# Expert parts moved from a projection to a recurrence, and a head norm split in two

## The chip, the cores and the metric

The kernel runs on one core of a Trainium2 chip. The metric is the device time of one execution in microseconds (us), the median of three runs. The engines are PE (matrix products), PEld (PE's weight loads, which overlap its products), DVE (vector), ACT (scalar functions), POOL (here mostly the issue of gathers) and SP (issue of other transfers). PE's clock has two levels, 1.2 and 2.4 GHz; the profile gives the granted clock as a share of the higher one.

## The reference

One decoder layer with two token mixers, on 1024 prompt tokens and 32 sample tokens (8 sequences of 4):

```python
n1  = rms_norm(x) * (1 + scale1) + shift1          # shift, scale, gate from c ("modulation")
h   = n1 @ w_in                                     # the projection: q|f|i|g, attention q|k|v, gates
o_a = hgrn(h)      # gated linear recurrence, 4 heads, state 128x128
#   per head: S = diag(f) S + k v ;  o = q S ;  then RMS norm of o over the head, * weight, * silu(g)
o_b = dilated_window_attention(h)
x  += gate1 * (sigmoid(gA) * (o_a @ w_a) + sigmoid(gB) * (o_b @ w_b)) @ w_out
x  += gate2 * PEER(n2)   # 8 heads, 16 experts picked of 16384 for each token and head:
#   sum over picks of  softmax(score) * gelu(n2 . u[pick]) * v[pick]
```

## The kernel before, in words

The tokens are worked off in two halves. The first half holds prompt tokens 0 to 511 (buffer names end in `_p`), the second prompt tokens 512 to 1023 and the 32 sample tokens (`_q`). Each half goes through norm, projection, recurrence, attention, merge, branches, output and the expert queries, each a phase with a barrier behind it.

**Expert parts.** PEER is cut into parts. One part gathers 2 x 128 expert rows of 8 KB on POOL's queue into one slot of a ring of five (`uv_ring`, L2899; parts 33 to 125 have `uv_more` besides, which is there in the second projection only), forms two dot products per row on DVE (L2987, 128x1024), a chain of small functions on ACT (L3017 to L3030), and four matrix products on PE (L3060, `expert_acc`). A slot comes free when the products are done. For every 16 parts DVE also does twelve steps of picking (L2915 to L2954: top 16 of the scores, their indices and weights). Parts of the first half's tokens are put beside the phases of the second half; those left at part 257 follow by themselves at the end (`experts_rest`).

How many parts stand beside a phase is decided when the program is written out. Each phase calls `beside.pe(us)`, `beside.dve(us)` and so on with the planned cost of its own step. The class `Beside` adds `us * much * rate` to what is due on that engine and writes out whole parts as they fall due. `much` is the phase's entry in the table `PACE`. The same table sets how the turns of the modulation are spread beside the first half's projection.

**The recurrence** (`hgrn_phase`, L957) works in tiles of 128 tokens (four chunks of 32), four of them in each half, and a sample tile in the second. For tile n+1 ACT's `gates_in` takes the sigmoid of the loaded gate (L1103), DVE's `forgets` (L1186 to L1190) makes the key and ACT its logarithm, DVE sums the logarithms, ACT takes four exponentials, and DVE's `scaled` (L1218 to L1221) multiplies them by key and query; the last product, `e_k`, signals `scaled_done`. PE's `turn_keys` then transposes the keys (L1302) and makes the scores (L1308). DVE copies both out (L1238 `k_rows`, L1239 `attn`; L1264 and L1265 for the sample tile), and PE goes on with `state_update` (L1291) and the outputs `o_out` (L1331), chunk by chunk with DVE's new state (L1248; L1276 for the sample tile).

At a tile's end comes the head norm: ACT squares the output (L1149), PE sums the squares with a matrix of ones (L1339), ACT takes the root (L1151), and DVE the reciprocal (L1225), output times weight times reciprocal (L1226) and times the gate (L1228). These steps borrow buffers of the next tile's gates: the square lies in `key`, root and reciprocal in `forget`, and the normed output in `logf`. Hence `gates_in(n + 1)` waits for the norm of tile n-1, and the Square waits for `scaled(n + 1)`.

SP issues a tile's loads (`load_raw`), near the end of the tile two before.

Of the kernel before, what the change touches and what calls it, by code (L numbers as in the profile page):

```python
# [14 lines left out]
P = 128  # L15
# [940 lines left out]
def hgrn_phase(nc, ph, span, beside, const, x, consts, dram, state, bounds, head_w, o_a, new_state_p, new_state_s):  # L956
# [13 lines left out]
    nil = sb("nil", [CHUNK, BLOCK], mybir.dt.bfloat16)  # L970
    square, root, rstd = key, forget, forget
    normed = logf
    reset = sb("chunk_reset", [P, P])
# [22 lines left out]
    scaled_done, pe_turned, rows_copied, updates_done = sem("scaled_done"), sem("k_turned_done"), sem("k_rows_copied"), sem("updates_done")  # L996
    chunk_done, state_done, squares, sums_done, roots_done = sem("o_chunk_done"), sem("state_done"), sem("o_squares"), sem("o_sums_done"), sem("o_roots_done")
    tile_done, s_row, update_s, s_ones = sem("o_tile_done"), sem("s_row_ready"), sem("s_update_done"), sem("s_ones_ready")
    state_stored, final_stored = [sem("state_stored0"), sem("state_stored1")], sem("p_state_stored")
# [12 lines left out]
    def _(sp):  # L1012
# [38 lines left out]
        for n, w, at in tiles:  # L1051
            if n:
                load_rows(n + 1)
            beside.sp(cost(n) * (0.2 if w == S_TOK else 0.4))
            if w == S_TOK:
                for b in range(DEC_B):
                    sp.wait_ge(s_row, b + 1)
                    sp.dma_start(st_out[:, b * HEADS:(b + 1) * HEADS, :], state_out[:, b % 2]).then_inc(state_stored[b % 2], 16)
                    beside.sp(cost(n) * 0.075)
            else:  # L1060
                for c in range(N_CH):
                    beside.sp(cost(n) * 0.1)
            load_raw(n + 2)
            beside.sp(cost(n) * 0.2)
            beside.gap("sp", 1)
# [23 lines left out]
    def _(act):  # L1089
# [7 lines left out]
        def gates_in(n):  # L1097
            if n >= N:
                return
            s, w = n % 2, tiles[n][1]  # L1100
            act.wait_ge(raw_in[s], 32 * (n // 2 + 1))
            at_least(act, tile_done, n - 1)
            nc.scalar.activation(forget[:, :, 0:w], f_raw[:, s, :, 0:w], ACT.Sigmoid).then_inc(sig_done, 1)  # L1103

        def silus(n):
            s, w = n % 2, tiles[n][1]
            act.wait_ge(row_in[s], 32 * (n // 2 + 1))
            order.link(nc.scalar.activation(g_in[:, s, :, 0:w], g_in[:, s, :, 0:w], ACT.Silu))

# [19 lines left out]
        logs(0)  # L1129
        exps(0)  # L1130
        beside.gap("act", 1)
        for n, w, at in tiles:
            gates_in(n + 1)
            beside.act(cost(n) * (0.2 if w == S_TOK else 0.4))
            if w == S_TOK:
                silus(n)
                for b in range(DEC_B):
                    beside.act(cost(n) * 0.075)
            else:
                logs(n + 1)  # L1140
# [10 lines left out]
            nc.scalar.activation(root[:, :, 0:w], sums[:, :, 0:w], ACT.Sqrt, bias=const["eps"][:, :],  # L1151
                                 scale=1.0 / DH).then_inc(roots_done, 1)
# [4 lines left out]
    def _(dve):  # L1157
# [50 lines left out]
        def scaled(n):  # L1208
# [24 lines left out]
        sums_of_logs(0)  # L1233
        scaled(0)
        for n, w, at in span.full:
            s = n % 2
            dve.wait_ge(pe_turned, n + 1)
            nc.vector.tensor_copy(k_rows[:], turned[:])  # L1238
            nc.vector.copy_predicated(attn[:], causal[:], scores[:].rearrange("p (h t) -> p h t", h=HEADS)).then_inc(rows_copied, 1)  # L1239
            forgets(n + 1)  # L1240
            beside.dve(cost(n) * 0.4)
            for c in range(N_CH):
# [11 lines left out]
                if c == 3:  # L1254
                    scaled(n + 1)
                beside.dve(cost(n) * 0.1)
            head_norm(n, s, P)
            beside.dve(cost(n) * 0.2)

        if span.samples:  # L1260
            n = N_P
            s = n % 2
            dve.wait_ge(pe_turned, n + 1)
            nc.vector.tensor_copy(k_rows[0:S_TOK], turned[0:S_TOK])  # L1264
            nc.vector.copy_predicated(attn_s[:], causal_s[:], scores[0:S_TOK, 0:HEADS * S_TOK].rearrange("p (h t) -> p h t", h=HEADS)).then_inc(rows_copied, 1)  # L1265
            beside.dve(cost(n) * 0.2)
# [3 lines left out]
            for b in range(DEC_B):  # L1270
# [8 lines left out]
                ins.then_inc(s_row, 1)  # L1279
                beside.dve(cost(n) * 0.075)  # L1280
            head_norm(n, s, S_TOK)
            beside.dve(cost(n) * 0.2)

    @block.tensor
    def _(pe):
# [28 lines left out]
        for n, w, at in span.full:  # L1314
# [11 lines left out]
            for c in range(N_CH):  # L1326
# [12 lines left out]
            nc.tensor.matmul(sums[:].rearrange("p h t -> p (h t)"), ones[:], square[:].rearrange("p h t -> p (h t)"),  # L1339
                             start=True, stop=True).then_inc(sums_done, 1)  # L1340
            turn_keys(n + 1)
            beside.pe(cost(n) * 0.2)
            beside.gap("pe", 1)

        if span.samples:
# [22 lines left out]
            for h in range(HEADS):  # L1368
                ins = nc.tensor.matmul(sums[:, h, 0:S_TOK], ones[:], square[:, h, 0:S_TOK], start=True, stop=True)
            ins.then_inc(sums_done, 1)  # L1370
# [1329 lines left out]
PART_SLOTS = 5  # L2700
MORE_FROM, MORE_TO = 33, 125
LEAD = 2
# [364 lines left out]
def experts_rest(nc, ph, experts, begin):  # L3067
# [27 lines left out]
    def _(pe):  # L3095
# [4 lines left out]
SPANS = (Span("_p", 0, 512, ((0, 512),), 512, False, True), Span("_q", 512, 544, ((0, 272), (272, 272)), 512, True, False))  # L3100
PACE = {norm_phase: 1.2, project_phase: 1.8, hgrn_phase: 1.5, attention_phase: 1.7, merge_phase: 1.25, branch_phase: 1.2, out_phase: 1.2,
        query_phase: 1.18}
# [220 lines left out]
```

## Time and profile before

| what | value |
|---|---|
| median of three runs (lowest, highest) | 4460.46 us (4442.94, 4477.84) |
| the profiled execution | 4468.66 us |
| its span, mean granted clock | 4466.9 us, 0.843 |
| first half's projection, recurrence | 60 to 395 us, 395 to 520 us |
| second half's projection | 1104 to 1820 us |
| second half's recurrence: start, four full tiles, sample tile | 1820 to 1862, 1862 to 1998, 1998 to 2078 us |
| the rest of the expert parts | 3042 to 4467 us |

A stretch is read by the engine whose busy time comes nearest to its length, and by which engine waits for which. Busy time of PE is modelled at the ends of its products. A wait is put down to the work that released it last. A record of DVE's dots is followed by a second one that reads the accumulator, so two records stand for one dot product there.

### The profile page before, as it was taken

The numbers are of one execution on the slowest core, as the hardware profiler recorded it, in microseconds if no ns is written. First come the engines' busy times: TensorE is split into PE (matmuls) and PEld (weight loads), VectorE is DVE, ScalarE is ACT, GpSimd is POOL, SyncE is SP. The second block draws the span as 40 slices with busy tenths as digits, with TensorE's granted clock in tenths as the row PEclk, the third lists the DMA queues.
The fourth block names the chain that finished last, engine by engine and source line by source line (L and its number), as shares of the span: only waits on it lengthen the run. The fifth ranks groups of instructions, "written<-read, shape, count | busy, mean of one in ns | idle before, by whom it ended". The sixth has DMA issues, their size and how long they took to land. (4 is left out here: it accounts for less than half of the span.)

```text
span 4466.9 us, 46777 instructions
## 1 busy us (share of the span) xinstructions
PE 3256.5 (73%) x14243; PEld 1720.6 (39%) x14243; DVE 2619.4 (59%) x6566; ACT 1959.2 (44%) x6698; POOL 1485.1 (33%) x1175
## 2 busy tenths in 40 slices
PE   6998878784999999676755677986555555555556
PEld 4677665642543346344432454652111111111111
DVE  2362534476557755594646636656766766766774
ACT  2122331145467744573543224544545545545554
POOL 4543102353332333221212112324444444444443
PEclk8998889887999999776887888987777867767778
DMA  6533244399999999886999988988999999999998
GB/s 258 197 137 125 78 143 173 114 361 355 393 381 361 369 382 374 288 304 222 376 320 361 373 290 298 368 341 352 421 405 421 418 400 418 414 400 418 415 407 331
DMA packets 313374, 1447.75 MB, mean 324 GB/s; under 512 B 42913, under 2 KB 104257, under 8 KB 164770
## 3 DMA queue, kind: packets, MB, share of 16 engines
q0 software_dynamic: 152064, 1107.36, 62.2%
q1 hardware_dynamic: 146690, 330.19, 20.9%
q10 hardware_dynamic: 14368, 7.21, 0.6%
q8 instruction: 113, 1.85, 0.2%
q14 instruction: 139, 1.14, 0.1%
HBM read 1377.25 MB, written 74.57 MB: 325 GB/s over the span
## 5 line engine op out<-in xcount | busy, mean ns | idle before, releaser
L2899 POOL DMA_INDIRECT uv_ring<-in_peer_uv,pick_idx x1024 | 1144.8, 1118 | 2270.6 <-PE expert_acc L3060 1939.2
L3060 PE MATMUL expert_acc<-uv_ring,diag 128*64 128x512 f32 x3968 | 1259.7, 771 | 690.9 <-ACT diag L3030 629.7
L2987 DVE SCALAR_TENSOR_TENSOR uv_ring<-uv_ring,n_pairs 128x1024 f32<-128x1024 f32 x1024 | 1245.2, 1229 | 667.2 <-DMA uv_ring<-in_peer_uv,pick_idx 635.0
L3060 PEld LDWEIGHTS expert_acc<-uv_ring,diag 128*64 128x64 f32 x3968 | 295.6, 164 | 1537.6 <-ACT diag L3030 977.7
L3017 ACT ACTIVATE gelu_cube<-dots_now 128x2 f32<-128x2 f32 x528 | 106.6, 202 | 929.4 <-DVE uv_ring L2987 861.8
L3025 ACT ACTIVATE pick_weight<-gelu_tanh,pick_share 128x1 f32<-128x1 f32 x1056 | 353.5, 382 | 17.5
L3030 ACT ACTIVATE diag<-half_pattern,pick_weight 128x64 f32<-128x64 f32 x1024 | 302.3, 342 | 16.7
L950 PE MATMUL h_acc_q<-in_w_all_q,n_all_q 128*128 128x512 f32 x640 | 285.5, 599 | 0.4 <-issue 0.3
L3020 ACT ACTIVATE gelu_tanh<-gelu_cube,dots_now 128x1 f32<-128x1 f32 x1056 | 255.4, 289 | 16.3
L3022 ACT ACTIVATE pick_share<-dots_now,pick_prob 128x1 f32<-128x1 f32 x1056 | 247.1, 281 | 0.0
L947 PE MATMUL h_acc_q<-n_all_q,in_w_all_q 128*128 128x272 f32 x896 | 218.5, 400 | 9.9 <-DMA in_w_all_q<-in_w_in 9.9
L947 PEld LDWEIGHTS h_acc_q<-n_all_q,in_w_all_q 128*128 128x128 f32 x896 | 168.4, 192 | 76.6 <-issue 32.4
L950 PEld LDWEIGHTS h_acc_q<-in_w_all_q,n_all_q 128*128 128x128 f32 x640 | 118.4, 190 | 163.3 <-issue 163.1
L3018 ACT ACTIVATE gelu_cube<-gelu_cube,gelu_a 128x2 f32<-128x2 f32 x528 | 157.2, 298 | 17.2
L2443 PE MATMUL peer_q_acc_q<-n_all_q,wq_raw_q 128*128 128x272 f32 x512 | 132.9, 422 | 17.6 <-DMA wq_raw_q<-in_peer_wq 16.2
L890 ACT COPY h_stage_q<-h_acc_q 128x272 f32<-128x272 f32 (+2 forms) x76 | 32.0, 422 | 253.4 <-PE h_acc_q L947 157.7
L147 POOL TENSOR_TENSOR in_w_lo_p<-in_w_p,in_w_hi_p 128x2048 fp32r<-128x2048 f32 x30 | 137.7, 4590 | 2.4
L950 PE MATMUL h_acc_p<-in_w_lo_p,n_hi_p 128*128 128x512 f32 x320 | 127.6, 399 | 10.5 <-DVE h_stage_p L924 10.5
L950 PE MATMUL h_acc_p<-in_w_hi_p,n_hi_p 128*128 128x512 f32 x320 | 126.5, 395 | 0.0
L950 PE MATMUL h_acc_p<-in_w_hi_p,n_lo_p 128*128 128x512 f32 x320 | 126.4, 395 | 0.0
L2443 PEld LDWEIGHTS peer_q_acc_q<-n_all_q,wq_raw_q 128*128 128x128 f32 x512 | 104.0, 206 | 41.7 <-DMA wq_raw_q<-in_peer_wq 16.5
L146 POOL CAST in_w_hi_p<-in_w_p 128x2048 fp32r<-128x2048 f32 x30 | 56.9, 1897 | 188.9 <-DMA in_w_p<-in_w_in 188.9
(458 smaller groups left out, 4820.3 us busy)
## 6 DMA issues: line engine op xcount, KB each, us to landing
in_w_p<-in_w_in SPq DMA_DIRECT2D x34, 1024.0 KB, 7.3
in_w_all_q<-in_w_in SPq DMA_DIRECT2D x17, 2048.0 KB
ada_w<-in_w_ada SPq DMA_DIRECT2D x10, 2048.0 KB, 8.3
uv_ring<-in_peer_uv,pick_idx POOLq DMA_INDIRECT x1024
past_keys_q<-in_past_keys SPq DMA_DIRECT2D x16, 1024.0 KB
past_rows_q<-in_past_values SPq DMA_DIRECT2D x16, 1024.0 KB
score_pair<-scores SPq DMA_DIRECT2D x66, 128.0 KB
wq_raw_p<-in_peer_wq SPq DMA_DIRECT2D x16, 512.0 KB, 5.6
```

Source lines behind the costliest of these rows:

```text
L147: pool.tensor_tensor(self.lo[b][:, c], self.raw[:, half], self.hi[b][:, c].bitcast(F32), ALU.subtract).then_inc(self.split_done, 1)
L947: ins = nc.tensor.matmul(acc[:, s, 0:k], w_part[b][:, c, at * P:(at + 1) * P], n_part[:, c, t0:t0 + k], start=start, stop=stop)
L950: ins = nc.tensor.matmul(acc[0:k, s, 0:WB], n_part[:, c, at * P:at * P + k], w_part[b][:, c, :], start=start, stop=stop)
L2443: ins = nc.tensor.matmul(acc[:, v % SLOTS, 0:n], w_part[:, u % 2, c, :], n_part[:, c, t0:t0 + n], start=(c == 0 and e == 0), stop=(c == DC ...
L2899: pool.indirect_dma_start(self.rows_of(part, s), None, self.x["peer_uv"][0], bass.IndirectOffsetOnAxis(ap=self.idx[:, q % 2, s, k:k + 1], ...
L2987: ins = dve.scalar_tensor_tensor(out=row, in0=row, scalar=1.0, in1=self.n2[:, tile % 2, s if tile < LAST_TILE else 0, :], op0=ALU.mult, op ...
L3018: link(act.activation(self.cube[:], self.cube[:], ACT.Identity, bias=self.const["gelu_a"][:], scale=GELU_B))
L3020: act.activation(self.tanh[:, s:s + 1], self.cube[:, s:s + 1], ACT.Tanh, scale=dots[:, s:s + 1])
L3022: ins = act.activation(self.share[:, s:s + 1], dots[:, s:s + 1], ACT.Copy, scale=self.prob[:, q % 2, k, s:s + 1])
L3025: ins = act.activation(self.weight[:, s:s + 1], self.tanh[:, s:s + 1], ACT.Identity, bias=self.share[:, s:s + 1], scale=self.share[:, s:s ...
L3030: ins = act.activation(self.diag[:, part % DIAGS, s, 0:pattern.shape[1]], pattern[:], ACT.Copy, scale=self.weight[:, s:s + 1])
L3060: ins = pe.matmul(self.acc[s * 64:(s + 1) * 64, c, :], self.diag[:, part % DIAGS, s, :], rows, start=first, stop=last)
```

## The change

It does two things. The table of paces makes room for 36 parts in place of 28 beside the second recurrence and for 91 in place of 99 beside the second projection; the extra slot's last part is 117 in place of 125. And the head norm is split. The squares now lie in `e_q` and the root in `e_k` of the same tile, which nothing else needs any more at that time. DVE first writes output times weight times gate to `o_a` (`leave`, which frees the output's bank), then does the copies of the next tile (`rows`), and then takes the reciprocal in place and multiplies `o_a` by it. PE does `turn_keys(n + 1)` ahead of the sums. Because the gates' buffers are no longer borrowed, ACT takes the sigmoid of tile n+2 after the exponentials of tile n+1, and DVE does `forgets(n + 2)` behind `scaled(n + 1)`; SP issues the loads of tile n+2 at the start of tile n.

```diff
-    square, root, rstd = key, forget, forget
-    normed = logf
+    square, root = e_q, e_k
@@ SP
             if n:
                 load_rows(n + 1)
+            load_raw(n + 2)
             beside.sp(cost(n) * (0.2 if w == S_TOK else 0.4))
...
-            load_raw(n + 2)
@@ ACT
             act.wait_ge(raw_in[s], 32 * (n // 2 + 1))
-            at_least(act, tile_done, n - 1)
...
         exps(0)
+        gates_in(1)
         beside.gap("act", 1)
         for n, w, at in tiles:
-            gates_in(n + 1)
...
                 exps(n + 1)
+                gates_in(n + 2)
                 silus(n)
...
-            act.wait_ge(scaled_done, min(n + 2, N))
             act.wait_ge(chunk_done, (n + 1) * N_CH)
-            nc.scalar.activation(square[:, :, 0:w], out[:, :, 0:w], ACT.Square).then_inc(squares, 1)
+            nc.scalar.activation(square[n % 2][:, :, 0:w], out[:, :, 0:w], ACT.Square).then_inc(squares, 1)
@@ DVE
+        def leave(n, s, w):
+            dve.wait_ge(squares, n + 1)
+            dve.wait_ge(silu_done, n + 1)
+            nc.vector.scalar_tensor_tensor(out=o_a[:, :, n * P:n * P + w], in0=out[:, :, 0:w], scalar=head_w[:, 0:1],
+                                           in1=g_in[:, s, :, 0:w], op0=ALU.mult, op1=ALU.mult).then_inc(tile_done, 1)
+
         def head_norm(n, s, w):
+            rstd = root[s][:, :, 0:w]
             dve.wait_ge(roots_done, n + 1)
-            link(nc.vector.reciprocal(rstd[:, :, 0:w], root[:, :, 0:w]))
-            link(nc.vector.scalar_tensor_tensor(out=normed[:, :, 0:w], in0=out[:, :, 0:w], scalar=head_w[:, 0:1],
-                                                in1=rstd[:, :, 0:w], op0=ALU.mult, op1=ALU.mult))
-            nc.vector.tensor_tensor(o_a[:, :, n * P:n * P + w], normed[:, :, 0:w], g_in[:, s, :, 0:w], ALU.mult).then_inc(tile_done, 1)
+            link(nc.vector.reciprocal(rstd, rstd))
+            dve.wait_ge(tile_done, n + 1)
+            nc.vector.tensor_tensor(o_a[:, :, n * P:n * P + w], o_a[:, :, n * P:n * P + w], rstd, ALU.mult)
+
+        def rows(n):
...
+            dve.wait_ge(pe_turned, n + 1)
+            nc.vector.tensor_copy(k_rows[0:w], turned[0:w])
+            nc.vector.copy_predicated(into[:], which[:], got.rearrange("p (h t) -> p h t", h=HEADS)).then_inc(rows_copied, 1)
...
         scaled(0)
+        forgets(1)
+        rows(0)
         for n, w, at in span.full:
             s = n % 2
-            dve.wait_ge(pe_turned, n + 1)
-            nc.vector.tensor_copy(k_rows[:], turned[:])
-            nc.vector.copy_predicated(attn[:], causal[:], scores[:].rearrange("p (h t) -> p h t", h=HEADS)).then_inc(rows_copied, 1)
-            forgets(n + 1)
             beside.dve(cost(n) * 0.4)
...
                     scaled(n + 1)
+                    forgets(n + 2)
                 beside.dve(cost(n) * 0.1)
+            leave(n, s, P)
+            rows(n + 1)
             head_norm(n, s, P)
             beside.dve(cost(n) * 0.2)
@@ PE
+            turn_keys(n + 1)
             pe.wait_ge(squares, n + 1)
             at_least(pe, roots_done, n)
...
-            turn_keys(n + 1)
@@ the tables
-MORE_FROM, MORE_TO = 33, 125
+MORE_FROM, MORE_TO = 33, 117
-PACE = {norm_phase: 1.2, project_phase: 1.8, hgrn_phase: 1.5, ...
+PACE = {norm_phase: 1.2, project_phase: 1.66, hgrn_phase: 1.93, ...
```

Two places show how the order moves. The first is DVE at the end of a full tile of the second half's recurrence. Before, with the reciprocal (L1225) ahead of the copies of the next tile (L1238, L1239) and a part's dots on either side:

```order
L2987 SCALAR_TENSOR_TENSOR uv_ring,dots_now<-uv_ring,n_pairs 128x1024 x2
L1225 RECIPROCAL forget_q<-forget_q 128x512
L1226 SCALAR_TENSOR_TENSOR logf_q<-o_out_q,hgrn_head_w,forget_q 128x512
L1228 TENSOR_TENSOR o_a_q<-logf_q,g_in_q 128x4x128
L2987 SCALAR_TENSOR_TENSOR uv_ring,dots_now<-uv_ring,n_pairs 128x1024 x2
L1238 COPY k_rows_q<-k_turned_q 128x512
L1239 COPY_PREDICATED attn_q<-chunk_causal_q,a_scores_q 128x512
```

Of the change, from the last step of `scaled` on:

```order
L1220 TENSOR_TENSOR e_k_q<-e_k_q,key_q 128x512
L1185 TENSOR_SCALAR forget_q<-forget_q,hgrn_bounds 128x128 x4
L1189 TENSOR_SCALAR key_q<-forget_q 128x512
L1225 SCALAR_TENSOR_TENSOR o_a_q<-o_out_q,hgrn_head_w,g_in_q 128x4x128
L1241 COPY k_rows_q<-k_turned_q 128x512
L1242 COPY_PREDICATED attn_q<-chunk_causal_q,a_scores_q 128x512
L1231 RECIPROCAL e_k_q<-e_k_q 128x512
L1233 TENSOR_TENSOR o_a_q<-o_a_q,e_k_q 128x4x128
L3000 SCALAR_TENSOR_TENSOR uv_ring,dots_now<-uv_ring,n_pairs 128x1024 x6
```

The copies now stand ahead of the reciprocal, `forgets` of the tile after next stands in front of them, and three parts' dots follow the norm where a part stood on either side of it.

The second is PE at the same place, before:

```order
L1331 MATMUL o_out_q<-cum_q,hgrn_state 128x32 x8
L3060 MATMUL expert_acc<-uv_ring,diag 64x512 x4
L1339 MATMUL o_sums_q<-key_q,ones 128x512
L1302 MATMUL k_turned_q<-ident,cum_end_q 128x128 x4
L1308 MATMUL a_scores_q<-cum_mid_q,e_k_q 128x128 x4
L3060 MATMUL expert_acc<-uv_ring,diag 64x512 x4
L1291 MATMUL state_update_q<-v_in_q,k_rows_q 128x128 x8
```

and of the change:

```order
L3073 MATMUL expert_acc<-uv_ring,diag 64x512 x4
L1315 MATMUL k_turned_q<-ident,cum_end_q 128x128 x4
L1321 MATMUL a_scores_q<-cum_mid_q,e_k_q 128x128 x4
L1353 MATMUL o_sums_q<-cum_mid_q,ones 128x512
L3073 MATMUL expert_acc<-uv_ring,diag 64x512 x4
L1304 MATMUL state_update_q<-v_in_q,k_rows_q 128x128 x8
L3073 MATMUL expert_acc<-uv_ring,diag 64x512 x8
```

The sums of the squares moved behind the turning of the next tile's keys and its scores. The number of a line of the experts is 13 higher in the changed kernel (L2987 is L3000, L3060 is L3073).

By the order of DVE's dots, the second recurrence holds 2 parts in its start, 19 in its full tiles and 7 in its sample tile before, and 2, 24 and 10 after; the tiles' steps of the pick go from 15 to 16, those of the sample tile from 7 to 10.

## Rows read from the trace of the kernel before

**Rows 1.** the head of the page

```profile
span 4466.9 us, 46777 instructions
```

**Rows 2.** busy time of each engine (instructions), clock, DMA share and GB/s by stretch

```profile
core 0: us, PE busy (x) PEld busy (x) DVE busy (x) ACT busy (x) POOL busy (x), PEclk, DMA share, GB/s
60.00:395.00 335.00, 315.34 (x1392) 242.57 (x1392) 114.46 (x272) 55.85 (x252) 180.95 (x56) 0.97 0.50 185
395.00:520.00 125.00, 107.92 (x540) 90.20 (x540) 73.67 (x193) 52.22 (x65) 12.89 (x4) 0.78 0.21 62
1104.00:1820.00 716.00, 707.75 (x2968) 354.87 (x2968) 409.66 (x1190) 387.16 (x1366) 211.74 (x196) 1.00 0.96 372
1820.00:1862.00 42.00, 13.02 (x50) 7.54 (x52) 21.70 (x56) 16.97 (x41) 10.49 (x6) 0.61 0.78 271
1862.00:1998.00 136.00, 106.56 (x473) 60.09 (x470) 124.53 (x353) 96.35 (x245) 37.75 (x37) 0.73 0.83 301
1998.00:2078.00 80.00, 56.62 (x212) 35.64 (x209) 46.18 (x121) 26.32 (x81) 12.62 (x14) 0.62 0.60 214
3042.00:4467.00 1425.00, 799.25 (x2184) 176.53 (x2184) 966.82 (x2376) 724.66 (x2784) 619.50 (x538) 0.76 0.99 405
```

**Rows 3.** waits in the second projection: engine, line, releaser; us in total, times, longest

```profile
PE h_acc_q L947 <- DMA in_w_all_q<-in_w_in: 9.9, 1, 9.9
...
DVE uv_ring L2987 <- DMA uv_ring<-in_peer_uv,pick_idx: 164.2, 76, 10.8
```

**Rows 4.** three of these stretches, PE and PEld for expert parts alone (L3060)

```profile
1104.00:1820.00 716.00, 188.68 (x792) 49.26 (x792) 1.00 0.96 372
1862.00:1998.00 136.00, 52.98 (x150) 12.57 (x146) 0.73 0.83 301
1998.00:2078.00 80.00, 23.70 (x56) 5.09 (x56) 0.62 0.60 214
```

**Rows 5.** DVE's dots alone (L2987), in the recurrence's full tiles

```profile
1862.00:1998.00 136.00, 43.07 (x74) 0.73 0.83 301
```

**Rows 6.** waits of PE and DVE in the full tiles, then DVE with the sample

```profile
PE state_update_q L1291 <- DVE attn_q L1239: 20.4, 3, 7.5
...
DVE hgrn_state L1248 <- PE o_out_q L1331: 7.2, 5, 2.6
...
DVE state_out_q L1276 <- PE state_update_q L1363: 32.0, 8, 18.9
```

**Rows 7.** a group of DVE's pick, full tiles: xcount | busy us, mean ns | idle

```profile
L2926 DVE MAX8 top_val<-cand 128x8 f32<-128x256 f32 x3 | 1.3, 428 | 0.1
```

**Rows 8.** DVE in time at the end of a full tile

```profile
start us, us, engine line op out<-in xcount [idle before <-releaser]
...
1888.38 3.35 DVE L1225 RECIPROCAL forget_q<-forget_q 128x512 f32<-128x512 f32 x1
...
1893.16 1.22 DVE L2987 SCALAR_TENSOR_TENSOR uv_ring<-uv_ring,n_pairs 128x1024 f32<-128x1024 f32 x1
...
1896.57 0.71 DVE L1239 COPY_PREDICATED attn_q<-chunk_causal_q,a_scores_q 128x512 f32<-128x512 int32 x1
```

**Rows 9.** the first expert matmuls of the sample tile, in time

```profile
2007.81 3.68 PE L3060 MATMUL expert_acc<-uv_ring,diag 128*64 128x512 f32 x8 [7.21 <-DVE attn_s_q L1265]
```

**Rows 10.** ACT's wait for a tile's loads in the second half's recurrence

```profile
ACT forget_q L1103 <- DMA q_in_q<-h_t: 15.8, 1, 15.8
```

**Rows 11.** the end of a tile in the first half in time, and PE's waits there

```profile
442.50 0.69 DVE L1221 TENSOR_TENSOR e_k_p<-e_k_p,key_p 128x512 f32<-128x512 f32 x1
443.27 0.60 ACT L1149 ACTIVATE key_p<-o_out_p 128x512 f32<-128x512 f32 x1 [3.41 <-DVE e_k_p L1221]
...
443.92 2.08 PE L1339 MATMUL o_sums_p<-key_p,ones 128*128 128x512 f32 x2 [2.78 <-ACT key_p L1149]
...
PE o_sums_p L1339 <- ACT key_p L1149: 9.4, 4, 2.9
...
PE state_update_p L1291 <- DVE attn_p L1239: 1.4, 1, 1.4
```

More of the change, by code:

```diff
@@ L997, in hgrn_phase @@
     chunk_done, state_done, squares, sums_done, roots_done = sem("o_chunk_done"), sem("state_done"), sem("o_squares"), sem("o_sums_done"), sem("o_roots_done")
+    silu_done = sem("silu_done")
     tile_done, s_row, update_s, s_ones = sem("o_tile_done"), sem("s_row_ready"), sem("s_update_done"), sem("s_ones_ready")
@@ L1107, in silus @@
             act.wait_ge(row_in[s], 32 * (n // 2 + 1))
-            order.link(nc.scalar.activation(g_in[:, s, :, 0:w], g_in[:, s, :, 0:w], ACT.Silu))
+            nc.scalar.activation(g_in[:, s, :, 0:w], g_in[:, s, :, 0:w], ACT.Silu).then_inc(silu_done, 1)
         def logs(n):
@@ L1146, in _ @@
                     beside.act(cost(n) * 0.1)
-            act.wait_ge(scaled_done, min(n + 2, N))
             act.wait_ge(chunk_done, (n + 1) * N_CH)
-            nc.scalar.activation(square[:, :, 0:w], out[:, :, 0:w], ACT.Square).then_inc(squares, 1)
+            nc.scalar.activation(square[n % 2][:, :, 0:w], out[:, :, 0:w], ACT.Square).then_inc(squares, 1)
             act.wait_ge(sums_done, n + 1)
-            nc.scalar.activation(root[:, :, 0:w], sums[:, :, 0:w], ACT.Sqrt, bias=const["eps"][:, :],
+            nc.scalar.activation(root[n % 2][:, :, 0:w], sums[:, :, 0:w], ACT.Sqrt, bias=const["eps"][:, :],
                                  scale=1.0 / DH).then_inc(roots_done, 1)
@@ L1221, in scaled @@
             nc.vector.tensor_tensor(e_k[s][:, :, 0:w], e_k[s][:, :, 0:w], key[:, :, 0:w], ALU.mult).then_inc(scaled_done, 1)
+        def leave(n, s, w):
[3 more added lines that the diff above has]
+                                           in1=g_in[:, s, :, 0:w], op0=ALU.mult, op1=ALU.mult).then_inc(tile_done, 1)
         def head_norm(n, s, w):
+            rstd = root[s][:, :, 0:w]
             dve.wait_ge(roots_done, n + 1)
-            link(nc.vector.reciprocal(rstd[:, :, 0:w], root[:, :, 0:w]))
-            link(nc.vector.scalar_tensor_tensor(out=normed[:, :, 0:w], in0=out[:, :, 0:w], scalar=head_w[:, 0:1],
-                                                in1=rstd[:, :, 0:w], op0=ALU.mult, op1=ALU.mult))
-            nc.vector.tensor_tensor(o_a[:, :, n * P:n * P + w], normed[:, :, 0:w], g_in[:, s, :, 0:w], ALU.mult).then_inc(tile_done, 1)
+            link(nc.vector.reciprocal(rstd, rstd))
+            dve.wait_ge(tile_done, n + 1)
+            nc.vector.tensor_tensor(o_a[:, :, n * P:n * P + w], o_a[:, :, n * P:n * P + w], rstd, ALU.mult)
+        def rows(n):
+            if n >= N:
+                return
+            w = tiles[n][1]
+            into, which, got = (attn, causal, scores[:]) if n < N_P else (attn_s, causal_s, scores[0:S_TOK, 0:HEADS * S_TOK])
+            dve.wait_ge(pe_turned, n + 1)
+            nc.vector.tensor_copy(k_rows[0:w], turned[0:w])
+            nc.vector.copy_predicated(into[:], which[:], got.rearrange("p (h t) -> p h t", h=HEADS)).then_inc(rows_copied, 1)
         forgets(0)
@@ L1262, in _ @@
             s = n % 2
-            dve.wait_ge(pe_turned, n + 1)
-            nc.vector.tensor_copy(k_rows[0:S_TOK], turned[0:S_TOK])
-            nc.vector.copy_predicated(attn_s[:], causal_s[:], scores[0:S_TOK, 0:HEADS * S_TOK].rearrange("p (h t) -> p h t", h=HEADS)).then_inc(rows_copied, 1)
             beside.dve(cost(n) * 0.2)
@@ L1280, in _ @@
                 beside.dve(cost(n) * 0.075)
+            leave(n, s, S_TOK)
             head_norm(n, s, S_TOK)
@@ L1336, in _ @@
                 beside.pe(cost(n) * 0.1)
+            turn_keys(n + 1)
             pe.wait_ge(squares, n + 1)
             at_least(pe, roots_done, n)
-            nc.tensor.matmul(sums[:].rearrange("p h t -> p (h t)"), ones[:], square[:].rearrange("p h t -> p (h t)"),
+            nc.tensor.matmul(sums[:].rearrange("p h t -> p (h t)"), ones[:], square[s][:].rearrange("p h t -> p (h t)"),
                              start=True, stop=True).then_inc(sums_done, 1)
-            turn_keys(n + 1)
             beside.pe(cost(n) * 0.2)
@@ L1368, in _ @@
             for h in range(HEADS):
-                ins = nc.tensor.matmul(sums[:, h, 0:S_TOK], ones[:], square[:, h, 0:S_TOK], start=True, stop=True)
+                ins = nc.tensor.matmul(sums[:, h, 0:S_TOK], ones[:], square[s][:, h, 0:S_TOK], start=True, stop=True)
             ins.then_inc(sums_done, 1)
```

2 lines of the change are left out of this document (1 added, 1 removed).

## The prediction

> **What bounds the kernel now.** I read the table of stretches first, then the waits, then single instructions. One profiled execution gives all durations: its own time is 4468.66 us for a span of 4466.9 us [rows 1], 8.2 us above the median of the three runs shown (4460.46). The three lie 35 us apart, so about 1% (44.6 us) is what a measurement of this kernel can tell from no change.
>
> The table of stretches [rows 2] shows four kinds of work. In the second half's projection (1104 to 1820) PE is busy 707.75 of 716 us at a clock of 1.00, and the DMA engines 0.96 of the time. In the four full tiles of the recurrence (1862 to 1998; the 42 us ahead of them are its start) DVE is busiest, 124.53 of 136 us, with PE at 106.56 and the DMA at 0.83. In the sample tile (1998 to 2078) nothing is full: PE 56.62 and DVE 46.18 of 80 us. In the rest of the expert parts (3042 to the end) the DMA is at 0.99. So the projection is PE's, the tiles are DVE's, the sample tile belongs to a chain of waits, and the end to the DMA. Because the same 271 parts stay in the DMA's stretch, the change can only move work between the projection and the recurrence. The order of both kernels agrees from the 156th part on.
>
> The waits bear this out. Across the projection PE waits 9.9 us for a transfer, once, and DVE waits 164.2 us for gathers [rows 3], which nobody on PE feels. In the tiles PE waits 20.4 us, three times, for DVE's copy_predicated, and DVE waits only 7.2 us for PE [rows 6].
>
> **1. Eight parts leave the projection.** A part's matmuls cost PE 188.68 us / 99 parts = 1.906 us there (792 records, 8 to a part) [rows 4]. Since PE has 8.25 us of idle time in 716, each part taken out should shorten it by that: 8 x 1.906 = **-15.2 us**. DVE, ACT and POOL lose work too, but are no bound there: DVE is busy 409.66 us [rows 2].
>
> I put that against the other reading, that the gathers set the pace. In the stretch where they do, 271 parts take 1425 us, 5.26 us each [rows 2]; 8 of them would be 42.1 us. The projection's 99 parts at that price would be 521 us of 716; what fills the rest of the DMA share are its weights. I stay with PE, whose row shows no room, while DMA's is 0.96 at 372 GB/s against 405 GB/s in the last stretch.
>
> The Trainium skill ("Perfetto Trace Analysis", section Identifying the Most-Contended Engine) speaks against this: matmul busy share is not a good measure of PE's nearness to its limit, and the busy share of weight loads and the use of HBM should be taken. By it PE would stand at 354.87 / 716 = 50% here, the DMA would be the bound, and the first term would be -42.1 us; the rows on waits, with PE held up once for 9.9 us, do not agree with it.
>
> **2. Eight parts join the recurrence.** By the order, the recurrence's start keeps 2 parts, its tiles go from 19 to 24, and its sample tile from 7 to 10.
>
> Tiles: a part's dots cost DVE 43.07 us / 18.5 parts = 2.33 us (74 records, 4 to a part) [rows 5]; five are 11.6 us. One more of the pick's steps comes along (16 for 15): between almost nothing and some 3 us, if it is the one with the 0.43 us maximum [rows 7] and five passes of that size; I take 2. DVE's work becomes 138.1 us. It had 11.5 us idle. If all of it is filled, the tiles take 138.1 (+2.1); if none, 149.6 (+13.6). PE would have 106.56 + 5 x 2.83 (52.98 us / 18.75 parts [rows 4]) = 120.7 us, within either. The DMA moves 301 GB/s x 136 us = 40.9 MB there; five parts of 2.13 MB (405 GB/s for 5.26 us) make it 51.6 MB, 127 us at 405 GB/s: hidden, but with less room than now.
>
> What decides between the ends is the parted norm. Before, the copy of k_rows stands behind the norm and its neighbours: the reciprocal starts at 1888.38 and copy_predicated ends at 1897.28 [rows 8], and PE's state_update waits for it. After, `leave` (one pass) and the two copies come ahead of the reciprocal, so state_update starts earlier by roughly the reciprocal, one multiply and the dots that stood between (3.35 + 0.69 + 2 x 1.15), 6 to 7 us a tile. The 20.4 us of PE's waits go; but PE was not the bound. What DVE gains is part of its 7.2 us of waits for o_out, whose matmuls follow state_update. DVE's passes per tile stay three in number, of the same sizes. Late next is the reciprocal's own chain: sums now stand behind turn_keys on PE, so the square root comes later by one turn_keys, with parts between on DVE to cover it. Without parts there it would show as DVE idle of 1 to 2 us a tile. I take **+8 us**, between the ends.
>
> Sample tile: three parts cost PE 3 x 23.70 / 7 = 10.2 us at the low clock of that stretch (0.62) [rows 2, 4]. There PE waited 7.21 us for the sample's copy_predicated [rows 9], behind the last tile's reciprocal; that order is turned round, so most of it goes. DVE has 32.0 us of waits for PE's state_update [rows 6], which hides its three dots and three pick steps. If the 7.21 us pay for the parts fully and the idle takes the rest: -5; if nothing hides: +10.2. I take **+4 us**.
>
> Start: `forgets(1)` now stands ahead of the first copies of k_rows. It waits for the second tile's sigmoid and its loads; the first such wait was 15.8 us on ACT [rows 10]. PE is busy 13.02 of 42 us there [rows 2], so a few us are covered: 0, at worst +4. Moved with it on the queues: SP issues the loads of tile n+2 at the start of tile n, ahead of its expert turns; ACT's next sigmoid stands mid-tile and waits for that load. Behind it on ACT are the silu, the parts' ACT chain and the Square, for which PE's sums wait. A tile lasts 136 / 4 = 34 us and the sigmoid stands near its middle, so the load has about 17 us, little over the 15.8 us just named; I price it at 0 too and leave its end to the range.
>
> Sum of the recurrence: +12 us, from -3 to +28.
>
> **3. First half.** There the tiles have no parts, but the same code. PE's sums wait for ACT's Square 9.4 us in four waits [rows 11]. The Square waited for e_k (442.50 to 443.19) although its input was there; sums start at 443.92. Now PE does turn_keys at the end of e_k, which starts 0.7 us sooner, and the copies no longer stand behind the reciprocal: 3 x 0.7 and most of the 1.4 us wait of state_update: **-3 us**, from 0 to -8 (all of the waits but the last tile's, which has no turn_keys).
>
> **4. Modulation.** The projection's pace also sets how the modulation's turns are spread through the first half's projection (60 to 395). The same turns lie there, with PE busy 315.34 of 335 us [rows 2], on whichever matmuls they land between: **0**, from -2 to +2.
>
> Sum: -15.2 + 12 - 3 + 0 = -6.2 us, 4462.4 us against the profiled execution and **4454 us** against the median.
>
> **The rivals.**
> *The projection is the DMA's.* Then it loses 42.1 us: 12 - 42.1 - 3 = -33, 4427 us. For it: the DMA at 0.96. Against it: PE's lone 9.9 us wait and the clock of 1.00 throughout. 6%. This is the outcome by the rule of the Trainium skill named in part 1.
> *The recurrence takes the parts for nothing.* If earlier copies give DVE and the sample tile back all that the parts cost: -15.2 - 3 = -18, 4442 us. For it: 11.5 us of idle DVE, and 33.8 in the sample tile. Against it: DVE at 124.53 of 136 with 13.6 us more to do. 22%.
> *The recurrence is bound by the ring of five slots.* A slot comes free when PE has done its matmuls, and these stand behind PE's waits for DVE; DVE's dots wait for the gather into it. If that loop has no slack, each added part costs what a part costs there on average, 258 us / 28 = 9.2 us: 8 x 9.2 = 74, and 74 - 18 = +55, 4516 us, slower. It decides from 18.2 / 8 = 2.3 us a part, and is over 1% from (18.2 + 44.6) / 8 = 7.9 us. For it: the DMA at 0.83 already, and six parts a tile of 35 us leave 5.8 us for a gather of 5.26. Against it: the tiles show no DVE wait for a gather worth a row. 10%.
> *The parts don't move.* The order shows that they do: none.
>
> **How the numbers follow.** The forecast has 62%; the four make 100. The likeliest case gives 4454. The forecast's own bounds are -15.2 - 3 - 8 - 2 = -28 and -15.2 + 28 + 0 + 2 = +15, 4432 to 4475 us; a median of three runs that spread by 35 us adds some 8 to either side, and the second rival lies inside. So 4425 to 4484, which leaves out most of the third rival and the lower half of the first. Faster by over 1% means under 4416, which only the low half of the first rival reaches: 0.03. Slower by over 1% is over 4505: most of the third, 0.07. The rest, 0.90.
>
> **What would show it.** The projection should be some 701 us with PE still at 0.98 or more; if near 674, the DMA bounded it. The recurrence should take some 270 us for 258, with PE's wait for copy_predicated in the tiles at a few us for 20.4, DVE's idle under 10 us, no wait of DVE for gathers, and the sample tile some 84 us. The first half's recurrence should lose about 3 us. I am wrong if DVE waits for gathers inside the tiles, if ACT stalls at the sigmoid for a load, or if the last stretch does not take 1425 us.

## The result and the profile after

The changed kernel is slower: 4490.77 us (median of 7 runs, 4480.6 to 4499.51) against 4457.8 us, also a median of 7. The ratio is estimated from all runs: 1.0068 with a 95% interval of 1.0052 to 1.0084, so some 30 us. The predicted 4454 us and the range up to 4484 us missed it. The profiled execution of the changed kernel took 4480.6 us, 12 us more than that of before (4468.66): it is the fastest of its seven runs, and that of before took longer than five of its seven, so the two profiles show less than half of the loss.

The stretches of the changed kernel follow, in the columns of [rows 2], cut where the work of one phase ends: the two phases of the first half, then the second projection, the recurrence's start, its tiles and its sample tile.

```profile
core 0: us, PE busy (x) PEld busy (x) DVE busy (x) ACT busy (x) POOL busy (x), PEclk, DMA share, GB/s
60.60:380.20 319.60, 311.90 (x1392) 240.35 (x1392) 110.37 (x272) 55.06 (x252) 180.95 (x56) 0.99 0.51 187
380.20:507.20 127.00, 105.21 (x517) 88.90 (x518) 69.66 (x191) 51.24 (x64) 12.86 (x4) 0.75 0.24 76
1098.10:1795.70 697.60, 690.96 (x2904) 350.26 (x2904) 384.02 (x1126) 361.71 (x1281) 189.58 (x180) 1.00 0.93 357
1795.70:1819.50 23.80, 5.24 (x18) 1.55 (x17) 17.27 (x56) 14.17 (x31) 8.83 (x6) 0.71 0.85 302
1819.50:1985.70 166.20, 120.69 (x545) 62.89 (x546) 142.94 (x380) 111.06 (x305) 52.23 (x48) 0.76 0.88 333
1985.70:2064.90 79.20, 61.47 (x216) 37.04 (x216) 49.15 (x137) 25.87 (x88) 15.28 (x16) 0.59 0.73 266
```

The same cuts of the kernel before (recurrence's start, tiles, sample tile):

```profile
1817.80:1841.10 23.30, 7.13 (x25) 1.93 (x24) 14.38 (x44) 14.21 (x31) 10.49 (x6) 0.75 0.82 264
1841.10:1998.40 157.30, 114.73 (x507) 66.32 (x508) 132.21 (x365) 99.89 (x256) 37.85 (x38) 0.70 0.81 297
1998.40:2068.00 69.60, 48.65 (x188) 32.66 (x189) 36.95 (x101) 21.76 (x69) 10.42 (x11) 0.61 0.59 209
```

The projection fell from 713.2 to 697.6 us, with PE still at 0.99 of it. The recurrence grew from 250.2 to 269.2 us: 9 in the tiles, 10 in the sample tile. Up to there the changed kernel was 3 us ahead in these two profiles. The loss appears behind, in phases that the diff doesn't name. Merge, branches and output, before:

```profile
2356.20:2517.70 161.50, 79.49 (x975) 43.16 (x975) 100.79 (x255) 43.71 (x170) 32.58 (x31) 0.73 0.97 379
2517.70:2625.20 107.50, 81.07 (x322) 54.89 (x321) 45.36 (x112) 30.94 (x83) 16.16 (x15) 0.86 0.90 326
2625.20:2721.00 95.80, 88.90 (x387) 60.55 (x388) 44.25 (x113) 22.54 (x83) 15.24 (x16) 0.96 0.73 266
```

and after:

```profile
2339.40:2511.40 172.00, 83.59 (x977) 43.62 (x978) 102.81 (x262) 46.11 (x180) 34.06 (x32) 0.69 0.93 361
2511.40:2625.30 113.90, 86.51 (x325) 56.63 (x325) 43.09 (x108) 28.29 (x73) 15.12 (x14) 0.85 0.81 289
2625.30:2728.30 103.00, 90.67 (x386) 61.36 (x386) 46.50 (x117) 24.98 (x93) 17.09 (x18) 0.93 0.71 261
```

These three take 24.1 us more (388.9 for 364.8), at a lower DMA rate. The phases of the norm and the queries behind them took 322.0 us for 317.8, and the last stretch, the rest of the expert parts, kept its length (1428.4 us for 1428.1). The attention ahead of the three took 274.5 us for 288.2; with the order of before it took 270.9 to 288.6 us over the profiles of the kernels below, so this difference is not shown to be the change's.

The table has the stages of one profile of each main kernel, in us. A stage ends with the last record of its own work (the first projection counts from 60 us; the projections end with h_acc, the recurrence with the sample's new state, the attention with the sample scores, then summed_s, branch_acc and mix_acc). The recurrence includes its start. The ratio to the kernel before is of the timed runs, each time against runs of the kernel before on the same chip.

| kernel | ratio (95%) | proj. 1 | rec. 1 | proj. 2 | rec. 2 | att. | merge | branches | output |
|---|---|---|---|---|---|---|---|---|---|
| before | 1 | 327.8 | 125.3 | 713.2 | 250.2 | 288.2 | 161.5 | 107.5 | 95.8 |
| after | 1.0068 (1.0052 to 1.0084) | 320.2 | 127.0 | 697.6 | 269.2 | 274.5 | 172.0 | 113.9 | 103.0 |
| norm_only | 0.9991 (0.9975 to 1.0007) | 326.4 | 123.7 | 716.6 | 239.0 | 275.1 | 157.6 | 107.5 | 93.9 |
| paces_only | 1.0089 (1.0069 to 1.0110) | 321.3 | 121.6 | 702.4 | 276.9 | 280.2 | 170.6 | 116.1 | 102.3 |
| after_mod_before | 1.0090 (1.0070 to 1.0110) | 328.6 | 123.4 | 702.1 | 271.2 | 275.6 | 170.3 | 114.2 | 104.3 |
| before_mod_after | 0.9994 (0.9982 to 1.0005) | 320.4 | 126.7 | 716.7 | 248.6 | 281.7 | 156.5 | 108.6 | 95.8 |
| before_lag | 1.0080 (1.0065 to 1.0095) | 328.3 | 120.6 | 713.1 | 249.2 | 279.8 | 176.1 | 113.9 | 103.5 |
| after_no_lag | 0.9996 (0.9983 to 1.0010) | 321.5 | 121.7 | 698.9 | 273.7 | 279.2 | 160.7 | 107.4 | 96.0 |
| norm_and_mod | 0.9963 (0.9949 to 0.9977) | 320.2 | 124.5 | 714.1 | 241.1 | 270.9 | 160.1 | 107.7 | 94.5 |

### The profile page after: what moved, and what is told of

It reads as the page before. It is cut to its first block and busy times, and to the rows that moved or that the text cites. A ratio compares the mean times of both kernels' runs of the same rounds, so it can differ in the third digit from the quotient of the medians.

```text
span 4478.8 us, 46778 instructions
## 1 busy us (share of the span) xinstructions
PE 3274.8 (73%) x14243; PEld 1717.7 (38%) x14243; DVE 2615.4 (58%) x6566; ACT 1943.2 (43%) x6695; POOL 1471.0 (33%) x1175
## 3 DMA queue, kind: packets, MB, share of 16 engines
q10 hardware_dynamic: 14368, 7.21, 0.5%
## 5 line engine op out<-in xcount | busy, mean ns | idle before, releaser
L3073 PE MATMUL expert_acc<-uv_ring,diag 128*64 128x512 f32 x3976 | 1278.9, 780 | 692.5 <-ACT diag L3043 643.5
L3000 DVE SCALAR_TENSOR_TENSOR uv_ring<-uv_ring,n_pairs 128x1024 f32<-128x1024 f32 x1026 | 1248.4, 1230 | 692.6 <-DMA uv_ring<-in_peer_uv,pick_idx 637.5
L3073 PEld LDWEIGHTS expert_acc<-uv_ring,diag 128*64 128x64 f32 x3976 | 296.7, 165 | 1558.0 <-ACT diag L3043 1014.1
L947 PEld LDWEIGHTS h_acc_q<-n_all_q,in_w_all_q 128*128 128x128 f32 x896 | 168.4, 191 | 73.9 <-issue 29.6
L950 PE MATMUL h_acc_p<-in_w_hi_p,n_lo_p 128*128 128x512 f32 x320 | 125.3, 391 | 0.0
```

What stands on the lines that cost most here:

```text
L947: ins = nc.tensor.matmul(acc[:, s, 0:k], w_part[b][:, c, at * P:(at + 1) * P], n_part[:, c, t0:t0 + k], start=start, stop=stop)
L950: ins = nc.tensor.matmul(acc[0:k, s, 0:WB], n_part[:, c, at * P:at * P + k], w_part[b][:, c, :], start=start, stop=stop)
L3000: ins = dve.scalar_tensor_tensor(out=row, in0=row, scalar=1.0, in1=self.n2[:, tile % 2, s if tile < LAST_TILE else 0, :], op0=ALU.mult, op ...
L3073: ins = pe.matmul(self.acc[s * 64:(s + 1) * 64, c, :], self.diag[:, part % DIAGS, s, :], rows, start=first, stop=last)
```

## The experiments

### The change taken apart

`norm_only` is the changed kernel with the paces of before:

```diff
-MORE_FROM, MORE_TO = 33, 117
+MORE_FROM, MORE_TO = 33, 125
-PACE = {norm_phase: 1.2, project_phase: 1.66, hgrn_phase: 1.93, ...
+PACE = {norm_phase: 1.2, project_phase: 1.8, hgrn_phase: 1.5, ...
```

> The changed recurrence (the parted norm, the earlier sigmoid and loads) with the paces and the extra slot's last part of before, so 99 parts beside the projection and 28 beside the recurrence. Theory 1 (the moved parts cost more than they give, the norm itself is no loss): 0 to 10 us faster than before, ratio 0.998 to 1.000; the second recurrence (1818 to 2083 before, 265 us) takes 255 to 265 us. Theory 2 (the new order of the norm loses the time itself): ratio 1.004 to 1.008, and the recurrence takes 275 us or more with 28 parts. Theory 3 (the slower spread of the modulation's turns in the first half): the paces are those of before, so ratio 1.000.

Measured: 0.9991. The recurrence took 239.0 us for 250.2. The profile of before is the longest of its kind here: over all profiles with 28 parts, those of later kernels included, the recurrence took 239.0 to 243.6 us with the new norm and 244.1 to 250.2 with the old, on average 7 us less. The split norm is no loss.

`paces_only` is the kernel before with the new paces:

```diff
-MORE_FROM, MORE_TO = 33, 125
+MORE_FROM, MORE_TO = 33, 117
-PACE = {norm_phase: 1.2, project_phase: 1.8, hgrn_phase: 1.5, ...
+PACE = {norm_phase: 1.2, project_phase: 1.66, hgrn_phase: 1.93, ...
```

> The recurrence of before with the new paces and the extra slot's last part 117: 91 parts beside the projection, 36 beside the recurrence. Theory 1: slower than before by as much as the change or more, ratio 1.006 to 1.012; projection 15 us shorter, recurrence some 20 to 30 us longer, and the stretches behind it longer too. Theory 2: ratio 0.998 to 1.001, the recurrence grows by less than the 15 us that the projection loses. Theory 3: ratio about 1.007, with the loss in the first half or in no stretch of the second.

Measured: 1.0089, as theory 1 has it. Theory 2 falls. The projection lost 10.8 us, the recurrence grew by 26.7, and merge, branches and output took 24.2 us more, as in the changed kernel.

The pace of the first half's modulation, set apart. `after_mod_before` is the changed kernel with 1.8 there, `before_mod_after` the kernel before with 1.66 (the line shown has 1.66 there in place of 1.8):

```diff
-                args[1].pace(PACE[run])
+                args[1].pace(1.8 if run is project_phase and not busy else PACE[run])
```

> The changed kernel, but the modulation beside the first half's projection is spread by the old pace 1.8. Theories 1 and 2: like the changed kernel, ratio to before 1.005 to 1.009. Theory 3: ratio 0.998 to 1.002. In the one profile of each, the first half's projection ended 8 us sooner with the slower spread: if the spread did that, this kernel's projection ends at about 388 us again, and its ratio is about 0.002 above the changed kernel's.

> The kernel before, but the modulation beside the first half's projection is spread by the new pace 1.66. Theories 1 and 2: ratio 0.998 to 1.000; the first half's projection ends at 380 us if the spread is worth its 8 us, at 388 us if that was chance. Theory 3: ratio 1.005 or more.

Measured: 1.0090 and 0.9994. Theory 3 falls: the lower pace does not cost. It even shortens the first projection: 320.2 to 321.9 us in all the profiles with 1.66, 324.4 to 334.6 in all with 1.8.

### The fraction of a part

The paces decide how many parts are due, and the count carries a fraction from phase to phase. At the start of the attention it stands at 156.670 before and at 156.483 after: in both the 156th part is done, but from there on every part falls due 0.187 of a part later, and where that crosses a step, the part's work stands behind that step. `before_lag` sets the count of before back by this much, `after_no_lag` raises that of the changed kernel:

```diff
             if run in PACE:
                 args[1].pace(PACE[run])
+                if busy and run is attention_phase:
+                    args[1].due = {name: due - 0.1868 for name, due in args[1].due.items()}
```

(`+ 0.1868` in `after_no_lag`.) From the attention on, `before_lag` has the order of the changed kernel on all engines, and `after_no_lag` that of before. On PE the set-back moves 25 parts by a step: two in the attention, seven in the merge, five from the branches to the end of the output, eleven behind them.

> The kernel before up to the end of the second recurrence; from the attention on, the parts' due count is set back by 0.187 of a part, to the 156.483 that the new paces leave there in place of 156.670, so that from the attention on every engine has the changed kernel's order. Theory 4 (the set-back moves single parts by one step against the merge, the branches and the output, and that costs the 25 to 30 us which the changed schedules lose behind the recurrence): ratio 1.004 to 1.007, merge about 171 us for 159, branches 114 for 108, output 103 for 95. Theory 5 (those stretches are slower because the parts reach them late or by a lower clock, as a consequence of what the recurrence does): ratio 1.000, these stretches as before.

> The changed kernel, but from the attention on the parts' due count is raised by 0.187 of a part, so that every engine has the order of before from there on. Theory 4: 20 to 30 us faster than the changed kernel, ratio to before 1.000 to 1.002; merge 159 us, branches 108, output 95. Theory 5: like the changed kernel, ratio 1.007 to 1.009.

Measured: 1.0080 and 0.9996. Theory 4 stands in both directions, though the set-back is worth more than the 25 to 30 us expected (1.004 to 1.007 and 1.000 to 1.002), and theory 5 falls: without one instruction more or less, 0.187 of a part costs the kernel before 36 us and gives the changed one 32. Merge, branches and output of `before_lag`:

```profile
2340.30:2516.40 176.10, 84.64 (x976) 43.79 (x978) 102.77 (x262) 46.11 (x180) 32.45 (x32) 0.70 0.92 353
2516.40:2630.30 113.90, 83.98 (x325) 55.79 (x325) 43.12 (x108) 28.30 (x73) 15.93 (x14) 0.84 0.80 289
2630.30:2733.80 103.50, 89.60 (x387) 60.61 (x388) 46.55 (x117) 24.98 (x93) 17.09 (x18) 0.93 0.71 259
```

The branches and the output are the changed kernel's to 0.5 us, the merge is 4 us longer. The waits name two places. In the merge PE waits longer for the past rows' loads (its waits there for DVE's `probs_spread`, 42.5 us in all before, are 7 us shorter); ahead of the output POOL waits for a barrier. Before, PE in the merge, and POOL in branches and output (engine, line, releaser: us in total, times, longest):

```profile
PE summed_s_q L1961 <- DMA past_rows_q<-in_past_values: 16.2, 6, 5.4
...
POOL uv_ring L2899 <- POOLq L3162: 16.0, 2, 8.1
```

and in `before_lag`:

```profile
PE summed_s_q L1961 <- DMA past_rows_q<-in_past_values: 31.1, 8, 6.2
...
POOL uv_ring L2899 <- POOLq L3164: 35.2, 2, 30.7
```

With the set-back the branches hold six turns in place of seven. (A turn issues a part's gather two parts ahead on POOL, and does the products two parts back on PE.) The 206th turn falls behind the barrier between branches and output, and part 208's gather with it: it starts 43 us behind part 206's first gather in place of 31.5.

The phases of the norm and the queries, which the table leaves out, have a share too. From the last output to the last score they took 320.0 to 328.7 us in the four kernels with the set-back (after, `paces_only`, `after_mod_before`, `before_lag`) and 314.5 to 318.6 us in the five of the table without it. On the average of these nine profiles the set-back costs 13 us in the merge, 7 in the branches, 8 in the output and 7 behind it: 35 us, next to the 36 and 32 of the timed runs. The attention and the last stretch differ by less than 2 us on average.

### Which turns carry it

Five kernels set back single turns or one phase's turns of the kernel before, with `LATE` holding 0.1868 for these:

```diff
-        while self.taken[name] < min(self.until, int(self.due[name] + 1e-3)):
+        while self.taken[name] < min(self.until, int(self.due[name] - LATE.get(self.taken[name], 0.0) + 1e-3)):
```

> The kernel before with one turn of the parts, the 187th, taken one step later on every engine (as the set-back of 0.187 does with some thirty turns): on PE part 185's products then stand behind the first sixteen of the merge's products with the past rows, not ahead of them. Theory 4a (this one part: its slot came free 36 us into the merge before and 56 us with the set-back, and the gather that waits for it left the DMA short for 19 us): ratio 1.002 to 1.004, merge about 170 us for 160. Theory 4b (no single part, the sum of many): ratio 0.999 to 1.001.

> The kernel before with the 206th turn alone one step later, which is behind the barrier between the branches and the output: POOL then issues part 208's gather in the output phase, and PE does part 204 there. Theory 4a (a gather held up by the barrier, 30.7 us on POOL with the set-back for 8.1 before): ratio 1.002 to 1.004, branches and output together some 12 us longer. Theory 4b: ratio 0.999 to 1.001.

> The kernel before with the set-back of 0.187 for the turns of the merge alone (185 to 199): seven parts move by one step on PE, the 206th turn stays. Theory 4a: as with the 187th turn alone, ratio 1.002 to 1.004. Theory 4b: more than with the 187th turn alone; merge 172 to 176 us for 160.

> The kernel before with the set-back of 0.187 for the turns of the attention alone (157 to 184): on PE parts 160 and 180 move by one step. If the costs of the sets add up and the attention carries the rest: ratio 1.002 to 1.004; if it carries nothing: 0.999 to 1.001.

> The kernel before with the set-back of 0.187 for all turns from the branches on (200 to 256), the 206th among them; fifteen to twenty parts move by one step. If the costs add up and these turns carry the rest: ratio 1.003 to 1.006, branches 113 us for 108 and output 103 for 95; if only the 206th counts: 1.000 to 1.002, output alone 7 us longer.

The first two of these and the merge ran on one chip, the attention and the branches on another.

| turns set back | ratio (95%) | attention | merge | branches | output |
|---|---|---|---|---|---|
| 187 | 1.0002 (0.9991 to 1.0013) | 284.6 | 161.2 | 110.2 | 94.5 |
| 206 | 1.0010 (0.9997 to 1.0022) | 281.9 | 156.3 | 109.1 | 102.6 |
| 157 to 184 (attention) | 0.9990 (0.9974 to 1.0006) | 274.9 | 160.0 | 107.7 | 96.1 |
| 185 to 199 (merge) | 1.0035 (1.0021 to 1.0049) | 288.6 | 171.7 | 114.0 | 95.8 |
| 200 to 256 (branches on) | 1.0029 (1.0013 to 1.0045) | 284.1 | 161.2 | 109.6 | 102.1 |

For the 187th turn theory 4a falls: it is worth nothing that can be measured, and the merge is as long as before. The merge's seven moved parts together cost 0.35%, with 10 us more in the merge and 6 in the branches, whose own turns were not touched. The 206th turn alone accounts for the output's 7 us in the profile, but its whole ratio has 1 in its interval, so it is not shown to cost anything by itself. With the turns from the branches on, the branches took 109.6 us and not the 113 expected; norm and queries took 331.3 us, for 323.1 and 326.0 with the order of before on the same chip. The three phases' sets give -0.0010 + 0.0035 + 0.0029 = 0.0054 against 0.0080 for all at once; their intervals add to about 0.003, so the difference is at the edge of what can be told. What in the merge makes its seven parts dear was not taken apart further: PE's longer wait for the past rows is seen (29.0 us in all in this kernel; 22.4 with the 187th turn alone, which cost nothing), and in `before_lag` the DMA's lower rate, but which of them drives the other stays open.

### The better version, and its neighbours

`norm_and_mod` is `norm_only` with the modulation at 1.66: what was found to gain, without the moved parts and so without the set-back.

```diff
-                args[1].pace(PACE[run])
+                args[1].pace(1.66 if run is project_phase and not busy else PACE[run])
```

> The changed recurrence with the paces of before, but the modulation spread by the new pace 1.66 in the first half's projection. If the 7 us that the first half's projection gained in each of three profiles and the 11 us that the norm gained in the second recurrence both reach the end: ratio 0.996 to 0.998. If the waits behind take them back: 0.999 to 1.000.

Measured: 0.9963, 4443.64 us, faster than both kernels. Each of its two parts alone was 0.9991 and 0.9994; that both together give more than their sum lies within the three intervals.

Two kernels put the count of this version ahead by 0.187: `norm_mod_ahead` from the attention on, `merge_ahead` for turns 186 to 199 alone.

```diff
+            if busy and run is attention_phase:
+                args[1].due = {name: due + 0.1868 for name, due in args[1].due.items()}
```

```diff
+LATE = {186: -0.1868, ..., 199: -0.1868}
```

> The changed recurrence, the paces of before for the parts and 1.66 for the modulation (0.9963 of before), with the due count 0.187 ahead in place of behind from the attention on; no turn crosses a barrier. If earlier is better throughout: ratio 0.993 to 0.996. If the count of before was merely a good one among its neighbours: 0.997 to 1.003.

> The changed recurrence with the paces of before for the parts, 1.66 for the modulation (0.9963 of before), and the merge's turns (186 to 199) ahead by 0.187: on PE parts 186, 189, 192 and 195 one step earlier. With all turns ahead, the profile's merge took 155 us for 160 and the rest lost more. If the merge's gain is real and stays alone: ratio 0.994 to 0.996; if it was chance: 0.996 to 0.998.

Measured: 0.9989 (0.9976 to 1.0001) and 0.9979 (0.9966 to 0.9992). The first is slower than without it (0.9963, 0.9949 to 0.9977); the second, on the other chip, overlaps with it and can't be told from it. Neither is faster. On PE their merges have the same order, yet took 155.0 and 168.4 us, so the order of a phase on PE does not set its length alone; whether the phases ahead, the chip or chance make the difference is not shown. Earlier is not seen to be better than the count of before.

## Why the prediction was wrong

**The step that failed** is in the first part: "the change can only move work between the projection and the recurrence. The order of both kernels agrees from the 156th part on." The parts agree, their place against the phases' own steps does not. That step set everything behind the recurrence to nothing; it is worth +32 us (1.0068 against 0.9996 of `after_no_lag`). No rival held it, since none put a price on the phases that the diff doesn't name.

**A term that was mis-sized** beside it is the recurrence's: +12 us were forecast and +19 measured in the pair of profiles, +24 on the average of all profiles with the old norm and 28 parts against the new norm and 36. Put into the forecast's sum of -6, the set-back's +32, the recurrence's 7 to 12 more, 3 that the first half did not give and -7 from the modulation make +29 to +34 us; 1.0068 is +30. That `after_no_lag` stands at 0.9996, next to the forecast of 4454, is luck as well: there the dearer recurrence and the cheaper first projection largely cancel.

The three measured kernels in a row give the whole account: norm and modulation, 0.9963; the eight parts moved as well, 0.9996; the set-back too, 1.0068. So -16, +15 and +32 us of some 4460, each to within 6 to 9 us. Moving the eight parts is a loss even without the set-back.

Point by point:

- *Projection, -15.2 us:* right, 713.2 to 697.6 us with PE at 0.99 and a single wait of 9.9 us as in [rows 3]. The rival in which the DMA sets its pace would have had it near 674. This is also the outcome by the rule of the Trainium skill ("Perfetto Trace Analysis", section Identifying the Most-Contended Engine), by which PE is to be judged by the share of its weight loads and not by that of its products. The measurement decides for PE, although its weight loads are busy only 350.26 of 697.60 us.
- *Tiles, +8 us:* +8.9, by two misses that cancel. DVE was to get 13.6 us more work and to fill some 5.6 us of its idle time with it; its work grew by 10.7 us (132.21 to 142.94), and its idle time shrank by 2 only. The split norm did what was said: the copies stand ahead of the reciprocal and no wait of PE for copy_predicated is left after the recurrence's start. PE then waits for ACT's `diag` of the parts, 18.3 us in six waits. DVE at the end of a tile, after:

```profile
start us, us, engine line op out<-in xcount [idle before <-releaser]
...
1865.25 0.75 DVE L1225 SCALAR_TENSOR_TENSOR o_a_q<-o_out_q,hgrn_head_w,g_in_q 128x512 f32<-128x512 f32 x1 [0.63 <-ACT cum_mid_q L1148]
1865.92 0.68 DVE L1241 COPY k_rows_q<-k_turned_q 128x512 f32<-128x512 f32 x1
1866.52 0.72 DVE L1242 COPY_PREDICATED attn_q<-chunk_causal_q,a_scores_q 128x512 f32<-128x512 int32 x1
1868.02 3.35 DVE L1231 RECIPROCAL e_k_q<-e_k_q 128x512 f32<-128x512 f32 x1 [0.78 <-ACT e_k_q L1150]
```

- *Sample tile, +4 us:* +9.6. Mis-sized: of the bounds -5 and +10.2 the upper was the right one. PE's busy time grew by 12.8 us (48.65 to 61.47) at a clock of 0.59 and its idle time shrank by 3 only; the 7.21 us wait of [rows 9] is gone, but did not pay for the parts.
- *Start, 0 to +4 us:* +0.5 to the first turned keys. `forgets(1)` ahead of the first copies does make PE wait, 12.07 us, behind the point where this stretch is cut; the second tile's keys are still turned 44 us behind the first's, for 46 before:

```profile
1834.35 3.09 PE L1304 MATMUL state_update_q<-v_in_q,k_rows_q 32*128 32x128 f32 x16 [12.07 <-DVE attn_q L1242]
```

- *The recurrence as a whole, +12 us:* +19 in the pair of profiles. Taken without the norm, eight parts cost more than that: with the new recurrence, 239.0 and 241.1 us with 28 parts became 269.2, 271.2 and 273.7 with 36, some 31 us, 3.9 a part. Beside the projection they cost 2.0 (715 us for 699 on average in the same five profiles). So nothing of them was hidden. `norm_only`'s tiles and sample tile show it, next to the changed kernel's above:

```profile
1842.60:1993.10 150.50, 114.73 (x504) 64.76 (x505) 129.44 (x358) 98.49 (x255) 39.19 (x37) 0.71 0.82 303
1993.10:2059.30 66.20, 49.55 (x190) 32.95 (x192) 39.29 (x110) 21.96 (x69) 12.59 (x12) 0.62 0.64 237
```

In the tiles DVE's work grew by 13.5 us and the time by 15.7; in the sample tile PE's by 11.9 and the time by 13.0. From the second tile's keys on DVE is busy 114.7 of 121.9 us in the changed kernel and 98.9 of 104.6 in `norm_only`; most of the idle time lies ahead of that, in the first tile. The rival of the ring of slots has the sign, but neither the size (9.2 us a part) nor the mark: DVE's waits for gathers in the tiles, by which the prediction would be wrong, are there and small:

```profile
DVE uv_ring L3000 <- DMA uv_ring<-in_peer_uv,pick_idx: 3.8, 2, 2.6
```

- *First half, -3 us:* nothing. With the old norm its recurrence took 120.6 to 128.2 us over all profiles, with the new one 121.7 to 127.5, on average 124.5 and 124.6. Of the 9.4 us of [rows 11] most moved on to turn_keys:

```profile
PE k_turned_p L1315 <- DVE e_k_p L1220: 6.5, 3, 2.2
```

- *Modulation, 0:* -7 us in the first projection, outside the 2 us that were allowed. PE's busy time fell from 315.34 to 311.90 us, and its wait for DVE's h_stage, 10.5 us before, is 6.8 (why the lower pace does that was not taken apart):

```profile
PE h_acc_p L950 <- DVE h_stage_p L924: 6.8, 4, 2.1
```

## What to carry to other kernels

Where a count with a fraction sets the place of background work, a pace is not local: a new pace hands a new fraction to every phase behind, and 0.187 of a unit cost more here (32 us) than the split norm and the modulation together gave (16 us). Compare the position of that work against each phase's own steps to the end of the program, not only the number of units per phase; and when a pace is changed, restore the fraction at the phase's end, so that the edit is measured alone. Work taken out of a stretch is worth its time there and costs its time where it goes, 2.0 and 3.9 us a part here, so a stretch with an idle engine is not yet a cheaper place.
